# Handing the last stores of a stage to the next one in a decoder trunk

### What does this kernel compute?

```python
def trunk(x, ...):
    for layer in range(2):
        h = rms_norm(x, norm_mix_g[layer])
        if layer == 0:   # stick-breaking attention beside gated DeltaNet, one output projection
            y, k_rows, v_rows, conv_tail, s_gdn = ab_mixer(h, ...)
        else:            # retention in chunks, rotary, SiLU gate, output projection
            y, s_ret = c_mixer(h, ...)
        x = x + y
        x = x + mem_xattn(rms_norm(x, norm_xa_g[layer]), mem_k[layer], mem_v[layer], xa_wq[layer], xa_wo[layer])
    return rms_norm(x, norm_final_g), ...

def mem_xattn(h, mk, mv, wq, wo):          # 4 heads, 256 memory tokens
    q = (h @ wq).reshape(b, t, XA_HEADS, XA_HEAD_DIM)
    s = jnp.einsum('bthd,bmhd->bhtm', q, mk) * (XA_HEAD_DIM ** -0.5)
    o = jnp.einsum('bhtm,bmhd->bthd', jax.nn.softmax(s, axis=-1), mv)
    return o.reshape(b, t, -1) @ wo
```

### What was edited?

The stages `sb_prompt`, `gdn_delta`, `chain`, `cross_attend`, `linear` and `retention` no longer wait for their last stores. They leave the pairs of semaphore and value in `under_way`. The next stage takes them and waits with `landed` ahead of its first load of that data, or ahead of its first write to a buffer that such a store may still read; `gdn_front` waits for those of `sb_prompt` at its end. `recycle` keeps these semaphores, clears the others and has one barrier behind it in place of one on each side.

Output buffers are moved by gaps in the allocation, so that a next stage doesn't lie over them at its start, and `in_raw` is allocated ahead of the gated DeltaNet stages. `gdn_delta` issues `early_inputs`, and the `chain` behind it starts with `ready=True` and `cold=1` (the default) in place of its own loads and `cold=3`. In `cross_attend` the keys and values of head 1 are loaded first, later heads are issued at odd batches ahead of the store and the sample pages, and `early_inputs` comes behind the last stores. `warm` at the ends of stages falls from 2 to 4 matmuls to 1 (ahead of the gate transposes in `gdn_front` it rises from 1 to 2).

```diff
     def recycle(self, most=100):
         if len(self.used) > most:
+            under_way = tuple(s for s, _ in self.under_way)
+            self.nc.clear_and_free_semaphores([s for s in self.used if not any(s is x for x in under_way)])
             self.nc.all_engine_barrier()
-            self.nc.clear_and_free_semaphores(list(self.used))
-            self.nc.all_engine_barrier()
-            self.used = ()
+            self.used = under_way
+    def take_under_way(self):
+        stores, self.under_way = self.under_way, ()
+        return stores
+def landed(eng, stores):
+    for stored, value in stores:
+        eng.wait_ge(stored, value)
...
 def chain(...):
     k.recycle()
+    stage_before = k.take_under_way()
...
             if not ready:
                 for kt in range(KT):
                     inputs(0, kt)
+            landed(sp, stage_before)
             for n in range(END):
...
             elif R < len(passes):
-                for u in range(4):
-                    sp.wait_ge(stored[u], 16 * (N - RES) // 4)
+                k.under_way = tuple((stored[u], 16 * (N - RES) // 4) for u in range(4))
...
                 pe.wait_ge(out_done, N - RES - 4)
-                k.warm(pe, 2, (N + 1) % BANKS)
+                k.warm(pe, 1, (N + 1) % BANKS)
...
 def gdn_delta(...):
...
+            sp.wait_ge(clip_done, NI)
+            sp.wait_ge(er_done, NI)
+            sp.wait_ge(out_stored[0], 16 * 2)
+            sp.wait_ge(out_stored[1], 16)
+            k.early_inputs(sp, og, 0)
             store_out(NCK - 3)
             store_states(2)
...
             sp.wait_ge(copied, 16 * len(copies))
-            sp.wait_ge(p_stored, 16)
             sp.wait_ge(st_stored, 16 * GH)
-            sp.wait_ge(out_stored[0], 16 * (NCK // 2 + 1))
-            sp.wait_ge(out_stored[1], 16 * (NCK // 2))
+            k.under_way = ((p_stored, 16), (out_stored[0], 16 * (NCK // 2 + 1)), (out_stored[1], 16 * (NCK // 2)))
...
 def cross_attend(...):
...
+            head_keys(1)
+            landed(sp, stage_before)
             sp.dma_start(qs[:, :, :], xq[:, :, T:NT].rearrange("t p n -> p t n")).then_inc(q_in, 16)
-            head(1)
+            head_queries(1)
             cache(2)
             cache(3)
             for n in range(NBATCH):
+                if n % PER == 1 and (n + 1) // PER + 1 < XH:
+                    head_keys((n + 1) // PER + 1)
+                    head_queries((n + 1) // PER + 1)
                 if n >= 2:
                     store(n - 2)
-                if n % PER == 0 and 2 <= n // PER + 1 < XH:
-                    head(n // PER + 1)
                 for j in range(2):
                     if NKV + 2 * n + j < 2 * S:
                         cache(NKV + 2 * n + j)
             store(NBATCH - 2)
-            sp.wait_ge(stored[0], 16 * (NBATCH // 2))
-            k.early_inputs(sp, og, 0)
             sp.wait_ge(so_done, 1)
             sp.dma_start(og[0:KT, :, T:NT].rearrange("t p n -> p t n"), so[:, :, :]).then_inc(so_stored, 16)
             store(NBATCH - 1)
-            sp.wait_ge(so_stored, 16)
-            for u in range(2):
-                sp.wait_ge(stored[u], 16 * (NBATCH // 2))
+            sp.wait_ge(stored[0], 16 * (NBATCH // 2))
+            k.early_inputs(sp, og, 0)
+            k.under_way = ((stored[1], 16 * (NBATCH // 2)), (so_stored, 16))
...
-            k.warm(pe, 3, 0)
+            k.warm(pe, 1, 0)
...
-        project_out(Pass(ins["w_oab"], 0, load=(og, 0)), queries(0), cold=3, **attention_next(0))
+        project_out(Pass(ins["w_oab"], 0, load=(og, 0)), queries(0), ready=True, **attention_next(0))
```

More of the change, by code:

```diff
@@ L131 @@
     used = ()
+    under_way = ()
     def semaphore(self, name):
@@ L330, in _ @@
                 store_sum(i, 0, c1, o12, out12, act12, st12)
-            for stored in (st_std0, st_std1, st11, st12, st21, st22):
-                sp.wait_ge(stored, 16 * P)
+            k.under_way = tuple((stored, 16 * P) for stored in (st_std0, st_std1, st11, st12, st21, st22))
         @block.gpsimd
@@ L353, in sums @@
                 pool.tensor_tensor(f4, r12, f2, ALU.subtract).then_inc(s_done, 1)
-            later = beside(pool, (st_std0, st_std1, st11, st12, st21, st22))
+            later = beside(pool, stage_before, (st_std0, st_std1, st11, st12, st21, st22))
             for i in range(P):
@@ L451, in _ @@
             high(0, HALF_A22)
+            landed(act, stage_before)
             act.copy(t4[0], quarter(k, 1, 0)).then_inc(t4_hi, 1)
@@ L535, in _ @@
                 product(E, s1_s4, b22, False, True, more=True).then_inc(mm_done, 1)
-            k.warm(pe, 3, 7)
+            k.warm(pe, 1, 7)
         for u in range(2):
@@ L587, in chain @@
         spilled = [sem(f"spilled{c}") for c in range(NCH)]
-        restored = [sem(f"restored{kt}") for kt in range(KT)]
+        restored = [sem(f"restored{kt}") for kt in range(KT)] if restore is not None else None
         pre_done, t_hi_done, t_lo_done = (sem(n) for n in ("t_words", "t_hi", "t_lo"))
@@ L998, in sb_prompt @@
         ql = sb("q_lo", [128, 2, 2, T], f32r)
-        gate, gated = sb("gate", [128, T]), sb("gated", [128, T])
+        gate = sb("gate", [128, T])
         kp, vp = sb("k_pages", [128, 2, G * 512]), sb("v_pages", [128, 2, G * 512])
@@ L1003, in sb_prompt @@
         suf, om = sb("page_suffix", [128, 2, W]), sb("page_masked", [128, 512])
-        s_gate, s_gated = sb("sample_gate", [128, 4, S]), sb("sample_gated", [128, 4, S])
+        s_gate = sb("sample_gate", [128, 4, S])
         vtok = sb("vtok", [128, 2, T // 128, 128])
@@ L1011, in sb_prompt @@
         a = sb("a", [128, 4, 512])
+        sb("gap", [128, 4252])
+        gated, s_gated = sb("gated", [128, T]), sb("sample_gated", [128, 4, S])
         raw_in, kh_done, qh_done, prepared = ([sem(f"{n}{u}") for u in range(2)] for n in ("raw_in", "kh", "qh", "prep"))
@@ L1071, in _ @@
             store(PAIRS - 1)
-            sp.wait_ge(stored, 16 * PAIRS)
-            sp.wait_ge(s_stored, 16)
+            k.under_way = ((stored, 16 * PAIRS), (s_stored, 16))
         @block.tensor
@@ L1179, in _ @@
             av(NT_ - 1)
-            k.warm(pe, 4, ZB)
+            k.warm(pe, 1, ZB)
         @block.vector
@@ L1992, in gdn_front @@
     k.recycle()
+    attended = k.take_under_way()
     nc, ALU, AF, f32, ps = k.nc, k.ALU, k.AF, k.f32, k.ps
@@ L2068, in _ @@
                 sp.dma_start(conv[t], y[:, t, :]).then_inc(stored, 16)
+            landed(sp, attended)
             sp.wait_ge(stored, 16 * NQK)
@@ L2095, in chunk_rows @@
                 last.then_inc(row_done, 1)
-            k.warm(pe, 1, 2)
+            k.warm(pe, 2, 2)
             pe.wait_ge(gates_in, 16)
@@ L2289, in sb @@
             return ctx.enter_context(nc.sbuf_tensor(k.name(name), shape, f32))
+        gc_rows = k.gc_rows
+        sb("gap", [128, NG * 128 - KT * CH])
         beta = sb("beta", [128, NCK + 1, GH])
@@ L2293, in gdn @@
         gs = sb("gs", [128, 2, GH * S])
-        with nc.sbuf_tensor(k.name("gc_rows"), [128, NG, 128], f32) as gc_rows:
-            gdn_front(k, ab, conv, *conv_ends, a_log, dt_bias, beta, cols, gs, gc_rows)
-            gdn_delta(k, conv, og, gains, ab, beta, cols, gs, gc_rows, state_in, state_p, state_s, copies, next_weights)
+        gdn_front(k, ab, conv, *conv_ends, a_log, dt_bias, beta, cols, gs, gc_rows)
+        gdn_delta(k, conv, og, gains, ab, beta, cols, gs, gc_rows, state_in, state_p, state_s, copies, next_weights)
 def gdn_delta(k, conv, og, gains, ab, beta, cols, gs, gc_rows, state_in, state_p, state_s, copies, next_weights):
@@ L2326, in gdn_delta @@
         copied = sem("copied")
-        s = sb("state", [128, 2, GH, 128])
         se = sb("state_decayed", [128, GH, 128])
@@ L2331, in gdn_delta @@
         gate = sb("gdn_gate", [128, 2, GH, CHUNK])
-        r, out = (sb(n, [128, 2, GH, 128]) for n in ("gn_r", "gn_out"))
+        r = sb("gn_r", [128, 2, GH, 128])
         sq, y = (sb(n, [128, GH, 128]) for n in ("gn_sq", "gn_y"))
@@ L2336, in gdn_delta @@
         kbs, vbs = sb("sample_k_scaled", [128, GH, S]), sb("sample_v_scaled", [128, GH, S])
+        s, out = sb("state", [128, 2, GH, 128]), sb("gn_out", [128, 2, GH, 128])
         s_done, ws_done, vn_done, ds_done, se_done, o_done, p_stored = (
@@ L2971, in cross_attend @@
         mx, nmx, sm, rs = (sb(n, [128, 2, NB]) for n in ("xa_mx", "xa_nmx", "xa_sum", "xa_rs"))
-        o = sb("xa_o", [128, 2, 2, BT])
         head_in, stored = ([sem(f"{n}{u}") for u in range(2)] for n in ("head_in", "stored"))
@@ L2985, in cross_attend @@
         om = sb("xs_masked", [2 * NR, HALF])
-        so = sb("xs_o", [128, KT, S])
+        sb("gap", [128, 5452])
+        o, so = sb("xa_o", [128, 2, 2, BT]), sb("xs_o", [128, KT, S])
         cached_in = [sem(f"cached{j}") for j in range(NKV)]
@@ L3004, in _, with head_keys @@
         def _(sp):
-            def head(h):
+            def head_keys(h):
                 u = h % 2
@@ L3009, in head, with head_queries @@
```

(26 more changed lines are left out.)

### What does the profiler show before the change?

The page is one execution under the profiler, slowest core; times in us unless marked ns, Lnnn a source line. Parts: engine busy times, 40 slices in busy tenths (PEclk is TensorE's granted clock), DMA queues, the critical chain, the costliest instruction groups (busy, mean ns, idle before and its releaser), DMA issues. The chain is left out here.

```text
span 2939.4 us, 45554 instructions
## 1 busy us (share of the span) xinstructions
PE 2752.4 (94%) x16871; PEld 2349.2 (80%) x16871; DVE 1582.4 (54%) x2498; ACT 972.5 (33%) x1751; POOL 681.7 (23%) x624
## 2 busy tenths in 40 slices
PE   7999999988899899999889999999989999999888
PEld 7988888734444699799649999999967769998567
DVE  5367677788646677452424434343448863351434
ACT  5311111245566111332233323333334442231331
POOL 0001222122231223220002225422237612220020
PEclk9999999989999999999999999999999999999999
DMA  7477998787614810321754233322268865314641
GB/s 272 140 250 264 347 340 317 255 255 228 175 39 154 249 53 27 112 84 51 247 174 143 82 109 118 109 97 106 97 207 274 275 221 166 103 63 154 226 140 65
DMA packets 300160, 498.82 MB, mean 170 GB/s; under 512 B 45114, under 2 KB 175803, under 8 KB 299587
## 3 DMA queue, kind: packets, MB, share of 16 engines
q1 hardware_dynamic: 280642, 429.13, 44.5%
q0 software_dynamic: 15120, 51.46, 5.1%
q10 hardware_dynamic: 4176, 15.32, 1.3%
HBM read 383.06 MB, written 117.00 MB: 170 GB/s over the span
## 5 line engine op out<-in xcount | busy, mean ns | idle before, releaser
L889 PE MATMUL ps<-in_hi,w_halves 128*128 128x344 f32 x1536 | 499.5, 325 | 11.1 <-DVE in_lo L800 11.0
L891 PE MATMUL ps<-in_hi,w_halves 128*128 128x344 f32 x1536 | 493.7, 321 | 0.0
L890 PE MATMUL ps<-in_lo,w_halves 128*128 128x344 f32 x1536 | 493.2, 321 | 0.0
L647 POOL TENSOR_TENSOR w_halves<-w_raw,w_halves 128x1024 fp32r<-128x1024 f32 x60 | 145.9, 2435 | 725.2 <-ACT w_halves L720 725.0
L889 PEld LDWEIGHTS ps<-in_hi,w_halves 128*128 128x128 f32 x1536 | 291.8, 190 | 19.0 <-DVE in_lo L800 17.9
L890 PEld LDWEIGHTS ps<-in_lo,w_halves 128*128 128x128 f32 x1536 | 291.2, 190 | 1.5 <-issue 0.4
L891 PEld LDWEIGHTS ps<-in_hi,w_halves 128*128 128x128 f32 x1536 | 291.5, 190 | 0.0
L1937 PE MATMUL ps<-in_hi,wv_hi 128*128 128x344 f32 x696 | 227.9, 327 | 3.8 <-DVE wv_lo L1785 3.8
L1938 PE MATMUL ps<-in_lo,wv_hi 128*128 128x344 f32 x696 | 223.0, 320 | 0.0
L1939 PE MATMUL ps<-in_hi,wv_lo 128*128 128x344 f32 x696 | 223.0, 320 | 0.0
L488 PE MATMUL ps<-in_hi,w_halves 128*128 128x344 f32 x640 | 204.8, 320 | 0.8 <-DVE residual L386 0.4
(11 more groups left out here) (435 smaller groups left out, 6095.7 us busy)
## 6 DMA issues: line engine op xcount, KB each, us to landing
k_pages<-in_cache_k SPq DMA_DIRECT2D x256, 256.0 KB, 4.6
v_pages<-in_cache_v POOLq DMA_DIRECT2D x160, 256.0 KB, 5.5
v_pages<-in_cache_v SPq DMA_DIRECT2D x96, 256.0 KB, 3.0
w_raw<-in_w_c SPq DMA_DIRECT2D x48, 512.0 KB, 4.2
in_raw<-og SPq DMA_DIRECT2D x120, 172.0 KB, 3.5
cc<-residual SPq DMA_DIRECT2D x120, 172.0 KB, 1.8
kq_raw<-in_w_mem SPq DMA_DIRECT2D x32, 512.0 KB, 4.1
w_words<-in_mem_k SPq DMA_DIRECT2D x16, 1024.0 KB, 5.9
```

What stands on the lines that cost most here:

```text
L647: return eng.tensor_tensor(w_lo[:, m % KT, :], raw[:, m % RAW, :], w_hi[:, m % KT, :].bitcast(f32), ALU.subtract)
L889: pe.matmul(acc(n), w_hi[:, t, a:b], h, start=(kt == 0), stop=False)
L890: pe.matmul(acc(n), w_hi[:, t, a:b], l, start=False, stop=False)
L891: last = pe.matmul(acc(n), w_lo[:, t, a:b], h, start=False, stop=(kt == KT - 1))
```

### How long did it take before?

| | before |
|---|---|
| time, median of 3 | 2944.26 us |
| profiled execution | 2941.08 us, span 2939.4 us |
| TensorE matmul busy | 2752.4 us (94%) |
| TensorE weight load busy | 2349.2 us (80%) |
| VectorE busy | 1582.4 us (54%) |
| ScalarE busy | 972.5 us (33%) |
| GpSimd busy | 681.7 us (23%) |
| DMA | 498.82 MB, mean 170 GB/s |

### What happened to the run time?

New time over old: 0.984, so faster.

The kernel after took 2896.40 us (median of four runs, 2891.61 to 2901.42) against 2943.88 us beside it: a ratio of 0.984 with a 95% interval of 0.9818 to 0.9862, so 47.5 us less. The forecast was 24 us less, and its range reached down to 2905 us.

What follows compares the result with a forecast made beforehand. With TensorE busy 94%, only seams and load waits could give time: 5 + 2.9 + 1.8 + 5.6 + 5 + 8 = 28 us, some 2 us for barriers, about a fifth given back: 24 us less, 2920 us (2905 to 2936).

Steps and rivals of the forecast that it cites:

- The premise: Whole kernel: TensorE is busy 94% of the span, so time can only come from seams and its load waits in cross attention.
- 8 of the 14.7 us: Cross attention: four TensorE waits for a head's keys, values or queries, 14.7 us; loads one batch earlier win 8 us.
- landing waits: Stage ends: waits for last stores; 5 us at cross attention, 2.9 query projections, 1.8 delta stage, 5.6 other seams.
- one barrier fewer: At each recycling between stages: one barrier less, some 2 us in all.
- first output projection: Start of the output projection behind the delta stage: input already loaded, three warming matmuls go to one, 5 us.
- a clock that falls at more seams: Ten seams: fewer warming matmuls cost some 1.5 us each; with late loads, about 2952 us; slower had chance 0.05.
- two ends of cross attention: Ends of both cross attentions: stores go first, about 3.67 us of issuing replaces 4.2 us of landing; 5 of 8.3 us won.
- A fifth will be given back: Whole sum: about a fifth is lost as the next stage's first loads become its limit, leaving 24 us.

### Why was the prediction wrong?

**Direction and place.** The forecast was faster, by 24 us, with the gain at the seams between stages and at TensorE's waits inside cross attention. The kernel became faster by 47.5 us, at just these places. The premise, that with TensorE busy 94% of the span time can only come out of its idle time, did not hold: between the two traces its idle time fell by 16.3 us and its busy time by 23.4 us. Busy time held filler, 68.1 us of warming matmuls that became 50.5, and work at a low clock.

**The main cause of the miss: a wait in cross attention was priced at half its length, and it costs half as much again as its length.** The prediction counted 8 of the 14.7 us in which TensorE waited for the keys, values and queries of a head. Issuing those loads one batch earlier, with nothing else changed, took the kernel from 2942.92 to 2921.91 us, 21.0 us less; putting only that order back into the changed kernel cost 22.5 us. So 13 of the 23.5 us by which the forecast fell short are this term. Two things were missed. The loads of a head were issued some 12 us earlier, counted from the start of the first cross attention, against a wait of 4.61 us, so the waits didn't shrink, they went: none is left in the trace. And the matmuls behind each wait had run at a granted clock of 0.59 to 0.68: the 256 matmuls of the scores fell from 69.9 to 62.6 us when the waits went. 14.7 and 7.3 make 22.0 us, near the 21.0 and 22.5 us of the runs; in the trace of the new order alone the two stages became 18.1 us shorter, a new wait of 2.4 us for the queries of the sample tokens included. The slow matmuls do come from the idle time: with the loads left late and TensorE kept busy on constants in the waits, the scores took 398 ns each in place of 423, against 401 in the changed kernel. Not every wait has such a tail: with the loads late and nothing in the waits, the scores behind two of the four, of 2.96 and 2.90 us, ran at a granted clock of 1.00.

The Trainium skill, "TensorE: Matmul & The Clock Gate", section "What's actually happening", says that the array has two rates, 1.2 and 2.4 GHz, and that an idle array falls to the lower one. The trace agrees: the granted clock was 0.59 to 0.68 behind the four waits, and over the whole of the two cross attentions it rose from 0.94 and 0.92 to 0.98 and 0.96 when the waits went. The low clock behind a wait belongs to its price, and it was left out of the sum.

**The seams were sized about right, but half of the reason was missing.** The prediction gave the seams 22.3 us before its discount: 15.3 us for landing waits, 2 us for one barrier fewer, 5 us for the first output projection that finds its input loaded. With the load order undone and all else in place the kernel was 24.0 us faster than before, and in the traces the twelve seams, from the last matmul of a stage that is not filler to the first of the next, fell from 60.0 to 42.3 us. But the landing waits alone do not make this. With the stores handed on and the old two to four warming matmuls at the stage ends, the kernel took 2911.66 us; without the hand-over and with the old matmuls 2917.66 us, and the intervals of these two overlap. Only with one warming matmul did handing on pay clear of the noise: 2896.40 against 2920.81 us. The reason is in the trace: with the stores handed on, the old two to four warming matmuls end later than the rest of the stage at six seams (0.30 us of idle time behind them), so the wait that was removed would have been replaced by TensorE's own filler. At two of these, behind the delta stage and retention, the filler had ended last in the kernel before already. The prediction named fewer warming matmuls at the stage ends only as a risk, a clock that falls at more seams. They are a condition of the gain. The time given for that way does not follow from its price either: ten seams at 1.5 us make 15 us, which on top of the forecast is 2935 us and not 2952.

**The two ends of cross attention** were to give 5 us of the 8.3 us of waiting. From last matmul to first matmul they went from 9.58 and 9.52 to 7.67 and 7.74 us, 3.7 us together: issuing the eight early loads, 4.12 us at one end, now stands where the landing stood, as the forecast said, and is longer than the 3.67 us counted.

**The first output projection** was to start 5 us sooner. The stage went from 194.7 to 188.9 us, of which 1.6 us belong to the seam at its end; 4.3 us are left for its start. This part was not run alone.

**"A fifth will be given back"**, 6 us, had no row behind it. The trace of the changed kernel does have new waits of TensorE: 1.8 us for VectorE at the start of the wide projection (0.3 us before), 1.7 us for the queries of the sample tokens, which the new load order alone brings too (2.4 us), and 2.4 us for a load in the delta stage, which is no mark of the hand-over, since it came to 1.9 us with the new load order alone. But the parts measured apart, 21.0 and 24.0 us, hold such costs already and were not to be reduced again: they add up to 45.0 of the 47.5 us, and the priced seams came out without a fifth less.

**What stays open.** Without the hand-over the changed kernel lost 24.4 us, and its seams were longer by 12.2 us only; between the two profiled executions the loss is 18.7 us. A lower clock would fit: over all executions the mean granted clock was 0.970 to 0.974 without the hand-over and 0.977 to 0.980 with it, and 0.66 against 0.83 at the start of the wide projection. But putting the warming matmuls back raised the mean to 0.975 to 0.977, left it at 0.66 there and gave 3.2 us, less than the runs of one kernel spread. What the other half is made of was not settled.

### What carries over to other kernels?

Price a TensorE wait at its idle time plus the slow matmuls behind it: compare the mean of the same matmul behind waits and elsewhere; here that made some 22 us of 14.7. A busy share is no bound either while filler counts as busy. If a wait for a load can be moved earlier by more than its length, count all of it, not a share. When a landing wait at a stage end is handed on, look at what ends second: filler matmuls that were free under the wait, as they were at four of six seams here, become the end of the stage and have to be cut with it. The wait itself must be kept somewhere. The Trainium skill, "DMA: Bandwidth & Descriptors", section "Two DMAs through the same engine are not ordered", says that only the completion semaphore orders a load behind the store whose bytes it reads; no run here shows what happens without it.

### What did the runs show of the hardware?

Three warming matmuls behind retention took 5.20 us with the stores handed on (4.52 us in the kernel before), and behind the wide projection of the kernel before three took 2.73 us:

```profile
2147.72 2.73 PE L171 MATMUL ps<-consts_sb 128*128 128x512 f32 x6
```

The granted clock over the first group was 0.54 of full, nearly all of it at 1.2 GHz (0.62 over the one of 4.52 us), and over the last 1.00, 2.4 GHz; the same filler took nearly double where the clock had fallen before it ran. Single profiled stages vary as well: `weave`, which the change doesn't touch, took 409.3 us in the trace before and 413.9 us after, so a difference of a few microseconds in one stage of one trace is not a finding.
